# An expert's paired blocks take the first matrix piece by piece together, and its first activations are transposed once

### Which function is being tuned?

```python
def clamped_swiglu(u):
    glu = jnp.minimum(u[..., ::2], SWIGLU_LIMIT)
    lin = jnp.clip(u[..., 1::2], -SWIGLU_LIMIT, SWIGLU_LIMIT)
    return glu * jax.nn.sigmoid(SWIGLU_ALPHA * glu) * (lin + 1.0)
...
def expert_block(args):
    idx, wt, e = args
    xb = h_pad[idx]
    u = xb @ w1[e] + b1[e]              # 1024 x 2048, 8.4 MB per expert
    y = clamped_swiglu(u) @ w2[e] + b2[e]   # 1024 x 1024, 4.2 MB per expert
    return y.astype(jnp.float32) * wt[:, None]
```

### What does the change do?

In a pair, TensorE takes each piece of the first matrix for both half blocks before it goes to the next piece, and frees it then. The transposing of the next step's inputs comes after the fifth piece. The turn of the expert's first activations, which was in every pair and in the single step, is done once per expert: after the single step if there is one, and else after the last pair, before the next expert's bias product. ScalarE copies both transposed inputs before it does the pair's two sigmoids, and the second copy waits for the second accumulator to be complete; it copies the turned activations once.

```diff
@@ ScalarE, in a pair, and behind the steps
                             s = act.snap(step, min_val=0, max_val=STEPS_MAX)
                             f = act.snap(full, min_val=0, max_val=STEPS_MAX)
-                            d = act.snap(down_step, min_val=0, max_val=STEPS_MAX)
-                            sigmoid(0, s)
                             act.wait_ge(xT_ps, s + 2)
+                            act.wait_ge(u_ps[0], s + 2)
                             take_xT(0)
-                            turn_first(d)
-                            sigmoid(1, f)
                             act.wait_ge(u_ps[1], f + 2)
                             take_xT(1)
+                            sigmoid(0, s)
+                            sigmoid(1, f)
...
                         for hf in range(2):
                             take_xT(hf)
-                        turn_first(d)
                         act.reg_add(step, step, 1)
+                    turn_first(act.snap(down_step, min_val=0, max_val=STEPS_MAX))
@@ TensorE
+            def up_pair(s, f, slot, arrived):
+
+                for hf, n in ((0, s), (1, f)):
+                    pe.wait_ge(xT_ok[hf], s + 1)
+                    pe.wait_ge(u_ok[hf], n + 1)
+                for k in range(KT):
+                    pe.wait_ge(w1_in[slot][k], arrived)
+                    for hf in range(2):
+                        for j in range(J):
+                            last = mm(bank[hf][H * j:H * j + H, :],
+                                      xT[:, hf, k % QM, H * (k // QM):H * (k // QM) + H],
+                                      W1[:, slot, k, UW * j:UW * j + UW], start=(k == 0), stop=(k == KT - 1))
+                        if k == KT - 1:
+                            last.then_inc(u_ps[hf], 1)
+                    if k < KT - 1:
+                        last.then_inc(w1_used, 1)
+                    if k == KT - 4:
+                        transpose_x(s + 1)
...
-                                up(0, s, s, slot, range(KT), False, w1_arrived)
-                                up(1, s, f, slot, range(5), True)
-                                transpose_x(s + 1)
-                                pe.wait_ge(act_ok, before + 1)
-                                turn_first()
-                                up(1, s, f, slot, range(5, KT), True)
+                                up_pair(s, f, slot, w1_arrived)
...
                         with pe.If((n_halves & 1) < 1):
                             load_halves(e + 1)
+                            pe.wait_ge(act_ok, before + 1)
+                            turn_first()
                             pe.wait_ge(b1_ok, biased)
                             next_bias(e, slot)
```

### What did one profiled run look like?

The page is one execution under the profiler, slowest core; times in us unless marked ns, Lnnn a source line. Parts: engine busy times, 40 slices in busy tenths (PEclk is TensorE's granted clock), DMA queues, the critical chain, the costliest instruction groups (busy, mean ns, idle before and its releaser), DMA issues.

```text
span 1381.6 us, 28802 instructions
## 1 busy us (share of the span) xinstructions
PE 1217.2 (88%) x8887; PEld 432.4 (31%) x8888; DVE 408.5 (30%) x886; ACT 218.3 (16%) x481; POOL 271.7 (20%) x420
## 2 busy tenths in 40 slices
PE   4899997378999999999899997979798989898985
PEld 1434445322333333333333332313232323232232
DVE  3222434612223222232232321213132223232226
ACT  2105632001111111111111110101011111011111
POOL 3024001111132132222221221212122212121111
PEclk9899997589999999999999998989899999999997
DMA  8874425499166668899999999999999999999664
GB/s 311 332 292 182 164 118 213 167 393 418 40 266 257 262 267 350 352 367 419 410 399 419 412 420 419 419 421 419 420 419 420 420 418 419 404 416 421 284 257 194
DMA packets 78182, 462.86 MB, mean 335 GB/s; under 512 B 12004, under 2 KB 12132, under 8 KB 29520
## 3 DMA queue, kind: packets, MB, share of 16 engines
q1 hardware_dynamic: 50000, 314.72, 56.1%
q10 hardware_dynamic: 17568, 126.14, 22.1%
q0 software_dynamic: 10592, 21.72, 4.5%
HBM read 453.08 MB, written 16.91 MB: 340 GB/s over the span
## 4 chain that ended last, share of the span: by engine, by line
PE 69%; DMA 18%; DVE 5%; ACT 3%; issue 2%; ACTq 1%; DVEq 0%; SPq 0%; POOL 0%; POOLq 0%
PE bank L1505 32%; PE bank L1533 19%; DMA W<-in_expert_w 16%; PE bank L1369 5%; PE bank L1411 4%; PE bank L1514 2%; DMA W<-in_w_ada 2%; PE bank L1329 2%; PE bank L1493 1%; DVE OV L1205 1%; PE bank L1691 1%; PE bank L1668 1%; PE bank L1578 1%; PE bank L1345 1%; PE bank L1460 0%
## 5 line engine op out<-in xcount | busy, mean ns | idle before, releaser
L1505 PE MATMUL bank<-W,OV 128*32 128x512 f32 x5056 | 562.9, 600 | 8.2 <-issue 8.2
L1533 PE MATMUL bank<-W,OV 128*32 128x512 f32 x2528 | 310.5, 626 | 65.8 <-DMA W<-in_expert_w 48.5
L1505 PEld LDWEIGHTS bank<-W,OV 128*32 128x32 f32 x5056 | 171.6, 111 | 377.7 <-issue 374.2
L1205 DVE TENSOR_TENSOR OV<-bank,OV 128x512 f32<-128x512 f32 x79 | 54.6, 692 | 356.8 <-PE bank L1505 356.8
L1533 PEld LDWEIGHTS bank<-W,OV 128*32 128x32 f32 x2528 | 75.6, 113 | 233.7 <-issue 158.4
L1218 DVE COPY OV<-bank 64x512 f32<-64x512 f32 x79 | 54.7, 693 | 313.8 <-PE bank L1533 313.8
L619 POOL DMA_INDIRECT OV<-h_rows,src_cur x104 | 106.2, 1021 | 61.1 <-POOL src_cur L614 44.2
L614 POOL COPY src_cur<-OV 128x2 int32 (+1 forms) x52 | 11.5, 221 | 434.2 <-PE bank L1493 400.2
L831 ACT ACTIVATE OV<-OV 128x256 f32<-128x256 f32 x79 | 35.5, 449 | 363.1 <-DVE OV L1207 363.1
L1369 PE MATMUL bank<-W 128*128 128x512 f32 x192 | 85.5, 599 | 0.0
L836 ACT ACTIVATE OV<-bank 128x256 f32<-128x256 f32 x108 | 41.5, 384 | 222.7 <-PE bank L1514 222.7
(11 more groups left out here) (265 smaller groups left out, 703.9 us busy)
## 6 DMA issues: line engine op xcount, KB each, us to landing
W<-in_expert_w SPq DMA_DIRECT2D x252, 1024.0 KB, 18.2
W<-in_expert_w ACTq DMA_DIRECT2D x120, 1024.0 KB, 16.9
W<-in_w_ada SPq DMA_DIRECT2D x24, 1024.0 KB, 7.1
W<-y_rows SPq DMA_DIRECT2D x8, 1024.0 KB, 13.1
W<-in_w_in SPq DMA_DIRECT2D x3, 2048.0 KB, 11.9
W<-in_w_out SPq DMA_DIRECT2D x1, 4096.0 KB, 15.7
store<-in_x SPq DMA_DIRECT2D x4, 512.0 KB, 5.0
h_rows<-W POOLq DMA_DIRECT2D x4, 512.0 KB, 3.3
```

The source lines that it names most:

```text
L1205: TTo(u_sb[:, hf, :], bank[hf][:, :], b1_cur, ALU.add).then_inc(u_ok[hf], 1)
L1505: last = mm(bank[hf][H * j:H * j + H, :], xT[:, hf, k % QM, H * (k // QM):H * (k // QM) + H], W1[:, slot, k, UW * j:UW * j + UW], start=(k ...
L1533: last = mm(bank[4 + hf][H * j:H * j + H, :], gT[:, hf, r, H * c:H * c + H], W2[:, c, r, HW * piece:HW * piece + HW], start=(c == 0), stop ...
```

### What were the times without the change?

| | |
|---|---|
| median time | 1384.87 us |
| the profiled execution | 1383.36 us, span 1381.6 us |
| TensorE matmul busy | 1217.2 us (88%) |
| VectorE, ScalarE, GpSimd busy | 408.5, 218.3, 271.7 us |
| chain that ended last | PE 69%, DMA 18%, DVE 5%, ACT 3% |
| up products in that chain (L1505) | 32% |
| down products in that chain (L1533) | 19% |
| loads of the experts' matrices in that chain | 16% |
| TensorE waiting for those loads, at L1533, 380 to 1340 us | 44.0 us, 18 times |
| read from HBM | 453.08 MB |

### What was predicted before the run?

TensorE was taken to bound the kernel up to about 620 us, the DMA from 860 to 1300. Early stage 12.5, four-half experts 2 and last expert 2 gave 16 us, less 2: 1399 us, range 1389 to 1408.

### Did it help?

The edit cost 2.4% of the run time.

The kernel became slower: 1417.59 us median (1416.29 to 1422.78) against 1386.2 us for the kernel before (four runs; 1384.87 further up is the median of three), a ratio of 1.0236, 95% interval 1.0212 to 1.0261, about +32 us.

A forecast was written before the change was run, and what follows sets the result against it.

The forecast's parts named there:

- the wait between pairs: Between pairs of one expert: the second bank is free about 2.7 us after the pair; early stage 6 x 2.7 = 16 us.
- The 0.3 us added for a sigmoid behind a copy: In the 2.7 us wait for the second bank: an estimated 0.3 us because the sigmoid now queues behind a copy.
- perhaps 2 in all remain: Three experts of four half blocks, 612 to 800 us, DMA nearly full: of 2.3 us each, about 2 us in all stay.
- the saved turns: Experts of 9, 7 and 5 half blocks save 4, 3 and 2 turns of TensorE: 9 x 0.4 = 3.6 us.
- Early stage: Experts of 9, 7 and 5 half blocks: TensorE's stage longer by some 12.5 us, later loads delayed as much.
- The last experts: Forecast only for the last expert: its one pair's activation is now waited for, about 2 us.
- The way to the other side: Earlier releases fill the DMA's last gaps from 620 us (8 us), pair waits small: 1380 us; faster by over 0.3% given 0.06.
- the 2 us that I took off for it: Taken off the 16 us sum for pieces freed up to 6 us earlier in even experts.

### Why was the prediction wrong?

**The outcome.** The kernel lost 32 us (1417.59 against 1386.2), mainly because both blocks of a pair now end together, and two engines that work strictly in the order of their programs serve them one after the other while TensorE waits. With VectorE reading both accumulators first and ScalarE copying the turned activations before its second sigmoid, the kernel took 1387.67 us: 27.6 of the 32 us are those two orders and what comes with them, a lower clock of TensorE in part. (The kernels with an altered order were measured beside a kernel before of 1383.1 us; what they give back is taken from the ratios.) The forecast was 1399 us (1389 to 1408): the direction was right, the size of the loss less than half.

**Right: the wait between pairs.** I had VectorE finish the first activation before it reads the second accumulator, and a next pair that starts 2.7 us late, nine times in the experts that have several pairs (six of them early, three in the experts of four half blocks, there booked at 2.3 us, net of the saved turn). The wait was there nine times, 19.2 us in total, 2.1 us each. The 0.3 us added for a sigmoid behind a copy did not come about: that sigmoid ended (643.02) before VectorE needed it (643.30). With VectorE reading both accumulators first, and nothing else altered but TensorE's wait for each, the kernel took 1398.06 us instead of 1417.59, 18.3 us less by the ratios.

**Wrong, the main step: that of the waits in the three experts of four half blocks "perhaps 2 in all remain", as the DMA is nearly full there.** These experts, with the light ones between them, cost 19.6 us in the profiled execution (210.27 us against 190.67): 6.4 us of the wait between pairs, 5.5 of a wait for ScalarE's copy, 5.1 of longer matmuls and 2.6 of small gaps. I took a full DMA for the limit, behind which idle time of TensorE would vanish. But the DMA share of 1.01 and 413 GB/s stood beside a TensorE that was busy 180.6 of 190.7 us and waited 1.9 us for loads: both were near their edge at once, and time added to TensorE lengthened the stage while the DMA fell to 374 GB/s. The chain of waits did go through two loads of 11.4 and 12.5 us there, but only 0.35 and 1.55 us of them were TensorE's waiting. The kernel that only turned once (1388.0 us) shows the same thing: 1.7 to 2.4 us of idle time in each of the three experts made their stage 4.8 us longer. With both orders altered the stage was back at 191.0 us.

**Missed: ScalarE's queue.** The change puts the copy of the turned activations behind both sigmoids. The second sigmoid needs VectorE's second activation, so in every expert with an even count the copy, and with it the first down product, waited for work that it doesn't depend on: 2.33 us in each expert of 4. I followed VectorE's order into its consequences and not ScalarE's. With the copy put before the second sigmoid alone, the kernel took 1402.1 us, 14.1 us less by the ratios. The Trainium skill, "Perfetto Trace Analysis", section "Tensor Engine Instruction (MATMUL, LD_WEIGHTS)", remarks that VectorE and ScalarE are strict FIFO; the trace agrees, as the copy started at 662.05, right behind the sigmoid (661.49, 0.43 us), while its input had been ready since 659.49.

**Missed: the clock.** Idle times of 2.1 to 2.3 us were followed at times by a stretch at the lower level, where 80 records took 10.49 us instead of 8.79. In the experts of four half blocks TensorE's matmuls took 5.1 us more in all, and in the expert of nine half blocks two of its four pairs took 1.7 us more each. Either altered order by itself brought TensorE's busy time in the former from 185.6 us to 180.8 (VectorE's) or 180.2 (ScalarE's), and both together to 180.6. So their savings overlap: alone they shortened that stage by 12.8 and 14.4 us, together by 19.2, and of the 8 us counted twice 5 are this busy time. In the whole kernel the medians give 18.3 and 14.1 us alone and 27.6 together; as the kernel with VectorE's order altered also lost 6 us behind the experts, that difference is not put down to the clock alone. That idle time brings the lower level is an inference from single executions: it also occurs once in this stage of the kernel before.

**Too large: the saved turns, 0.4 us each, 3.6 us in all.** With the turn once per expert alone, the three heavy experts became 2.1 us shorter, 0.2 us per turn. In the changed kernel nothing is left of it: from one pair's start to the next in the expert of seven took 16.81 us (452.83 to 469.64), 14.68 without the wait of 2.13, against 14.70 before, from the transposing in one pair to that in the next (455.56 to 470.26).

**Early stage, right by two errors.** For the experts of nine, seven and five half blocks 12.5 us were forecast and 15.2 came: less wait (6 x 2.13 = 12.8 us, not 16), no savings, and 3.4 us of low clock in two pairs that I had not counted. These make 16.2; about 1 us came back elsewhere in the stage, 0.7 of it in its first pair (0.9 us lost to the lower level, where it was 1.6 before). That the sum is near the forecast is luck.

**The last experts.** I allowed 2 us for the last one. All of those with 2 half blocks turn right behind their one pair, which cost 4.9 us up to the last and 2.4 us in it (24.1 to 26.5 us from its start to its last matmul). The two altered orders together don't help there: these experts up to the last were 4.8 us and what follows 3.8 us longer than before, and that is where this kernel loses its remaining 5 us, as the experts of three were 5.1 us shorter. Three more experts of two lie among those of three, where TensorE waited 34.1 us for loads before and 26.8 after: there the new waits only took the place of old ones.

**The way to the other side** (earlier releases fill the DMA's last gaps, 1380 us) did not occur as a gain of the release, and neither do the 2 us that I took off for it show. The stage of the experts of three half blocks was 3.9 us shorter after the change, but it was 6.9 us shorter too (412.1 against 419.0) in the kernel that only turned once and released its pieces as before. Why it varies was not settled.

### What carries over to other kernels?

When a change lets two results end together that used to end apart, follow each engine that serves them through its program order: first free what the next producer waits for, and put nothing ahead of a short copy that it doesn't need. A DMA share of 1.0 says that the transfers are busy, not that they have the last word: ask how long TensorE waited for them, and where that is near zero count added idle time in full. Price idle time on TensorE above its length where the clock was seen to be lower behind it, and expect the savings of two such waits to overlap.

### What did the runs show of the hardware?

Idle times of 2.13 us between runs of matmuls of some 15 us were followed by the 1.2 GHz level in some places and not in others: of the second pairs of the three experts of four half blocks two took 10.49 us for 80 records and one 8.79. With ScalarE's copy put ahead of the second sigmoid, so that the expert's other idle time of 2.33 us was gone, all three took 8.79 us. With the wait between pairs gone instead, the first 16 records behind the 2.33 us took 3.37 us in one expert and 1.92 in the other two.

Shorter idle times were followed by it too. In the kernel before, in an expert of one half block, TensorE was idle for 1.14 us and, after two records of a turn (0.50 us), for 0.74 us; the 32 records behind took 5.34 us, where 32 took 3.64 elsewhere:

```profile
796.85 5.34 PE L1533 MATMUL bank<-W,OV 128*32 128x512 f32 x32 [0.74 <-ACT OV L836]
...
798.00:800.00 2.00, 2.00 (x12) 0.55 (x8) 0.00 (x0) 0.00 (x0) 0.00 (x0) 0.50 0.96 387
```
